# Two feed-forward layers: high weights times high and low input as one product of 512 columns

## The diff under test

In the second and third feed-forward (256 columns, "alone") the low input is laid beside the high one in the same tile, 512 columns for each chunk: in_high for the layer's input, act_both for the gated result. High weights then multiply both in one matmul of 512 columns into a whole bank; low weights times high input go, as before, as 256 columns into the bank's first half. A product is two matmuls in place of three. The bank's two halves are added on eviction: ScalarE copies the first half to SBUF (half_taken), VectorE adds the second to it; this is done for gate and for up, SiLU runs on the sum, and VectorE multiplies from SBUF. The down products' chunks are added to down_acc as 512 columns; ahead of the rest block one addition of 8 x 256 columns joins its halves. The rest block's down products stay three matmuls. The weights of these slots (from the third slot of a feed-forward on) are rounded by ScalarE, behind the up half's copy; VectorE keeps the subtraction. down_acc is cleared by GpSimd.

```diff
@@ -940,15 +942,17 @@
             round_dve(book, high, ring[:, at])
             low_dve(ring_part[:, at], ring[:, at], high).then_inc(sem("slot_split"), 1)
 
-        def slot_high_act(book, n, highs, fresh=False, used=None):
+        def slot_high_act(book, n, highs, fresh=False, used=None, i=None):
 
             if not fresh:
-                book.eng.wait_ge(sem("slots_used"), n if used is None else used)
-            book.eng.wait_ge(sem(f"slot_landed{n % RING}"), 16 * (n // RING + 1))
+                used = n if used is None else used
+                book.eng.wait_ge(sem("slots_used"), used if i is None else used + i * RING)
+            landed = 16 * (n // RING + 1)
+            book.eng.wait_ge(sem(f"slot_landed{n % RING}"), landed if i is None else landed + i * 16)
             nc.scalar.activation(highs[n], ring[:, n % RING * SLOT:(n % RING + 1) * SLOT], ACT.Copy)\
                 .then_inc(sem("slot_rounded"), 1)
 
-        def slot_low_dve(book, n, highs):
+        def slot_low_dve(book, n, highs, i=None):
             at = slice(n % RING * SLOT, (n % RING + 1) * SLOT)
             book.eng.wait_ge(sem("slot_rounded"), book.up("slot_rounded"))
             low_dve(ring_part[:, at], ring[:, at], highs[n]).then_inc(sem("slot_split"), 1)
...
@@ -1030,7 +1034,8 @@
                     t = slice(SEQ * s, SEQ * (s + 1))
                     if c:
                         book.eng.wait_ge(sem("in_high"), book.up("in_high"))
-                        ins = nc.vector.scalar_tensor_tensor(h_part[:, c - 1, t], hv[:, c - 1, t],
+                        low = h_part[:, c - 1, t] if sides == 2 else in_high[:, c - 1, SEQ:]
+                        ins = nc.vector.scalar_tensor_tensor(low, hv[:, c - 1, t],
                                                              shift(l, m, c - 1, s),
                                                              high[:, c - 1, t].bitcast(F32), ALU.add, ALU.subtract)
                 if c:
...
@@ -1104,6 +1109,15 @@
             w.t += tile is None
             w_high = (highs[n] if highs else slot_high[n % 2])[:, at:at + P]
             w_low = ring_part[:, n % RING * SLOT + at:n % RING * SLOT + at + P]
+            if both is not None:
+
+                whole = (out_ap, w_high, both)
+                half = (out_ap[:, 0:SEQ], w_low, both[:, 0:SEQ])
+                one, two = (whole, half) if start else (half, whole)
+                m = nc.tensor.matmul(*one, start=start, stop=False)
+                if first:
+                    m.then_inc(sem("slots_used"), 1)
+                return nc.tensor.matmul(*two, start=False, stop=stop)
             m = nc.tensor.matmul(out_ap, w_high, high, start=start, stop=False)
             if first:
                 m.then_inc(sem("slots_used"), 1)
...
@@ -1165,8 +1179,22 @@
                 if j == per - 1:
                     w.t += TILES
 
-        def ffn_block_pe(book, w, low, cols, nf, first_use=False, after=None):
+        def ffn_block_pe(book, w, low, cols, nf, first_use=False, after=None, rest=False):
             pair = []
+            alone = cols == SEQ
+            low = in_high[:, :, SEQ:] if alone else low
+            a_high, a_low = (act_both[:, :, 0:SEQ], act_both[:, :, SEQ:]) if alone else (act_high, act_low)
+
+            def up_product(b, k, tile=None):
+                return split_product(book, w, PS[b][:, :], in_high[:, k, 0:cols], low[:, k, 0:cols], k == 0, k == DC - 1,
+                                     tile=tile, both=in_high[:, k, :] if alone else None)
+
+            def down_product(b, k, tile=None):
+                merged = alone and not rest
+                return split_product(book, w, PS[b][:, 0:512 if merged else cols], a_high[:, k, 0:cols],
+                                     a_low[:, k, 0:cols], k == 0, k == nf - 1, tile=tile,
+                                     both=act_both[:, k, :] if merged else None)
+
             if first_use:
                 for _ in range(2):
                     pair.append(book.next_bank())
...
@@ -1195,8 +1221,7 @@
                     if group == 0:
                         book.eng.wait_ge(sem("act_split"), book.up("act_split"))
                     for b in banks:
-                        m = split_product(book, w, PS[b][:, 0:cols], act_high[:, k, 0:cols], act_low[:, k, 0:cols],
-                                          k == 0, k == nf - 1)
+                        m = down_product(b, k)
                         if k == nf - 1:
                             m.then_inc(full(b), 1)
             if after:
...
@@ -1207,11 +1232,71 @@
...
+                        m = down_product(b, k, at + k * DC // 2 + c - DC // 2)
                     m.then_inc(full(b), 1)
                     after(c, book.turn - 1)
                 w.t += nf * DC // 2
+
+        def slots_ahead(n, ahead):
+
+            return {at: slot_high[at % 2] for at in range(n + 2, n + ahead)}
+
+        def ffn_alone_act(book, nf, n, i, ahead, down_turns=DC):
+
+            highs = slots_ahead(n, ahead)
+            todo = list(highs)
+            def half_taken(into):
+                b = book.next_bank()
+                book.eng.wait_ge(full(b), book.filled())
+                nc.scalar.activation(into, PS[b][:, 0:SEQ], ACT.Copy).then_inc(sem("half_taken"), 1)
+
+            for f in range(nf):
+                half_taken(silu_buf[f % 2][:, SEQ:])
+                book.eng.wait_ge(*book.freed(book.turn - 1))
+                nc.scalar.activation(silu_buf[f % 2][:, 0:SEQ], silu_buf[f % 2][:, SEQ:], ACT.Silu)\
+                    .then_inc(sem("gated"), 1)
+                half_taken(act_buf[:, SEQ:])
+                if todo:
+                    slot_high_act(book, todo.pop(0), highs, i=i)
+            book.turn += down_turns
+            for at in todo:
+                slot_high_act(book, at, highs, i=i)
+
+        def ffn_alone_dve(book, nf, n, i, ahead, between=None, final=None, chunks=DC):
+
+            highs = slots_ahead(n, ahead)
+            todo = list(highs)
+
+            def halves_added(into):
+                b = book.next_bank()
+                book.eng.wait_ge(sem("half_taken"), book.up("half_taken"))
+                nc.vector.tensor_tensor(into, into, PS[b][:, SEQ:], ALU.add).then_inc(free(b), 1)
+
+            for f in range(nf):
+                halves_added(silu_buf[f % 2][:, SEQ:])
+                halves_added(act_buf[:, SEQ:])
+                book.eng.wait_ge(*book.freed(book.turn - 1))
+                book.eng.wait_ge(sem("gated"), book.up("gated"))
+                nc.vector.tensor_tensor(act_buf[:, 0:SEQ], silu_buf[f % 2][:, 0:SEQ], act_buf[:, SEQ:], ALU.mult)\
+                    .then_inc(sem("multiplied"), 1)
+                book.eng.wait_ge(sem("multiplied"), book.up("multiplied"))
+                high, low = act_both[:, f, 0:SEQ], act_both[:, f, SEQ:]
+                round_dve(book, high, act_buf[:, 0:SEQ])
+                low_dve(low, act_buf[:, 0:SEQ], high).then_inc(sem("act_split"), 1)
+                if todo:
+                    slot_low_dve(book, todo.pop(0), highs, i)
+                if between:
+                    between(f, i)
+            for c in range(chunks):
+                if todo and c % 4 == 0:
+                    slot_low_dve(book, todo.pop(0), highs, i)
+                b = book.next_bank()
+                book.eng.wait_ge(full(b), book.filled())
+                if final:
+                    final(c, b).then_inc(free(b), 1)
+                else:
+                    nc.vector.tensor_tensor(down_acc[:, c, :], down_acc[:, c, :], PS[b][:, :], ALU.add)\
+                        .then_inc(free(b), 1)
 
         def ffn_block_act(book, cols, nf, down_turns=DC):
             for f in range(nf):
...
@@ -1292,17 +1386,31 @@
             return between
 
         def ffn_dve(book, j, cols, keep, final=None, in_loop=None, in_rest=None):
+            alone = cols == SEQ
             with nc.vector.Fori(0, FFN_LOOPS) as i:
-                book.enter(i, 16, {"rounded": FB + SLOTS_BLOCK})
-                ffn_block_dve(book, cols, FB, FFN_AT[j], i, SLOTS_BLOCK + 2, in_loop)
+                if alone:
+                    book.enter(i, 16, {"gated": FB, "half_taken": 2 * FB, "slot_rounded": SLOTS_BLOCK, "multiplied": FB,
+                                        "rounded": FB})
+                    ffn_alone_dve(book, FB, FFN_AT[j], i, SLOTS_BLOCK + 2, in_loop)
+                else:
+                    book.enter(i, 16, {"rounded": FB + SLOTS_BLOCK})
+                    ffn_block_dve(book, cols, FB, FFN_AT[j], i, SLOTS_BLOCK + 2, in_loop)
                 book.leave(FFN_LOOPS)
             book.eng.wait_ge(*book.freed(book.turn - 1))
+            if alone:
+                nc.vector.tensor_tensor(down_acc[:, :, 0:SEQ], down_acc[:, :, 0:SEQ], down_acc[:, :, SEQ:], ALU.add)\
+                    .then_inc(sem("acc_whole"), 1)
+                book.eng.wait_ge(sem("acc_whole"), book.up("acc_whole"))
             for c in range(DC):
```

(54 more changed lines are left out.)

## What the kernel has to compute

```python
def swiglu(h, w_gate, w_up, w_down):
    return (jax.nn.silu(h @ w_gate) * (h @ w_up)) @ w_down

def dense_swiglu(x, w_gate, w_up, w_down):
    return (jax.nn.silu(x @ w_gate) * (x @ w_up)) @ w_down
```

## The kernel as it stood

| | |
|---|---|
| median of 3 runs (lowest to highest) | 2634.66 us (2633.25 to 2637.51) |
| the profiled execution, its span | 2633.57 us, 2631.3 us |
| TensorE matmul busy | 2526.7 us (96%), 16849 matmuls |
| TensorE weight load busy | 2155.9 us (82%) |
| VectorE busy | 1993.9 us (76%) |
| ScalarE busy | 1166.8 us (44%) |
| mean granted TensorE clock | 0.985 |
| chain that ended last: TensorE, VectorE, ScalarE | 91%, 5%, 2% |

### Profiler output for the unedited kernel

How to read it: one execution, slowest core, us unless ns; L and a number is a source line. 1 busy time by engine, 2 the same in 40 slices (tenths; PEclk the granted TensorE clock), 3 DMA queues, 4 the chain that set the end, 5 groups by cost and what they waited for, 6 DMA issues and landing times.

```text
span 2631.3 us, 42668 instructions
## 1 busy us (share of the span) xinstructions
PE 2526.7 (96%) x16849; PEld 2155.9 (82%) x16849; DVE 1993.9 (76%) x2454; ACT 1166.8 (44%) x1493; POOL 65.7 (2%) x101
## 2 busy tenths in 40 slices
PE   6999999999999999989999988999999999999998
PEld 3877888888779999677998787888888888888886
DVE  4958777778536886657878756888888888889887
ACT  4354100003421002343003455777777777777776
POOL 0100100000000000000001000000000000000000
PEclk9999999999989999999999898999999999999999
DMA  8714544443315554122544321999899989999996
GB/s 339 284 73 161 192 168 167 167 167 115 110 49 212 176 186 158 73 95 101 189 176 155 118 90 59 375 366 374 334 374 365 377 332 375 364 352 357 366 372 250
DMA packets 90392, 599.64 MB, mean 228 GB/s; under 512 B 9728, under 2 KB 12800, under 8 KB 23552
## 3 DMA queue, kind: packets, MB, share of 16 engines
q1 hardware_dynamic: 77280, 543.20, 54.9%
q0 software_dynamic: 12960, 54.26, 5.8%
HBM read 596.37 MB, written 1.05 MB: 227 GB/s over the span
## 4 chain that ended last, share of the span: by engine, by line
PE 91%; DVE 5%; ACT 2%; DMA 1%; issue 1%; SPq 0%; DVEq 0%; ACTq 0%
PE bank L1107 13%; PE bank L1111 12%; PE bank L1110 12%; PE bank L2189 8%; PE bank L2193 8%; PE bank L2192 8%; PE bank L2224 4%; PE bank L2220 4%; PE bank L2223 4%; PE bank L505 4%; PE bank L1375 1%; ACT arena L1397 1%; PE bank L1354 1%; PE bank L521 1%; DMA ring<-in_stream 1%
## 5 line engine op out<-in xcount | busy, mean ns | idle before, releaser
L929 DVE TENSOR_TENSOR ring_part<-ring,arena_part 128x2048 fp32r<-128x2048 f32 (+1 forms) x482 | 1081.3, 2274 | 23.7 <-ACT arena_part L948 9.1
L2499 ACT ACTIVATE arena_part<-ring 128x2048 fp32r<-128x2048 f32 x339 | 647.1, 1920 | 191.6 <-DMA ring<-in_stream 191.0
L1107 PE MATMUL bank<-arena_part 128*128 128x256 f32 (+1 forms) x2184 | 697.2, 319 | 19.5 <-DVE h_part L929 6.2
L1111 PE MATMUL bank<-arena_part,ring_part 128*128 128x256 f32 (+1 forms) x2184 | 692.6, 317 | 0.0
L1110 PE MATMUL bank<-h_part,arena_part 128*128 128x256 f32 (+1 forms) x1656 | 524.7, 317 | 0.0
L1107 PEld LDWEIGHTS bank<-arena_part 128*128 128x128 f32 x2184 | 415.9, 190 | 56.2 <-issue 23.1
L1111 PEld LDWEIGHTS bank<-arena_part,ring_part 128*128 128x128 f32 x2184 | 416.0, 190 | 27.6
L2189 PE MATMUL bank<-arena_part,h_part 128*128 128x512 f32 x896 | 354.1, 395 | 0.0
L2193 PE MATMUL bank<-arena_part,h_part 128*128 128x512 f32 x896 | 349.6, 390 | 0.0
L2192 PE MATMUL bank<-ring_part,h_part 128*128 128x512 f32 x896 | 348.9, 389 | 0.0
L1110 PEld LDWEIGHTS bank<-h_part,arena_part 128*128 128x128 f32 x1656 | 315.5, 191 | 20.2
(11 more groups left out here) (342 smaller groups left out, 2926.4 us busy)
## 6 DMA issues: line engine op xcount, KB each, us to landing
ring<-in_stream SPq DMA_DIRECT2D x515, 1024.0 KB, 4.9
arena<-in_ada_stream POOLq DMA_DIRECT2D x80, 512.0 KB, 4.6
consts<-in_small POOLq DMA_DIRECT2D x1, 2800.0 KB, 11.4
arena<-in_c_rows POOLq DMA_DIRECT2D x2, 1024.0 KB, 6.1
arena<-in_ab_bias POOLq DMA_DIRECT2D x1, 2048.0 KB, 10.1
arena<-in_t_bias POOLq DMA_DIRECT2D x1, 2048.0 KB, 8.3
x_stream<-in_x_t SPq DMA_DIRECT2D x1, 1024.0 KB, 7.6
x_stream<-in_ctx_t SPq DMA_DIRECT2D x1, 1024.0 KB, 9.5
```

The source lines that it names most:

```text
L929: return nc.vector.tensor_tensor(low, value, high.bitcast(F32), ALU.subtract)
L1107: m = nc.tensor.matmul(out_ap, w_high, high, start=start, stop=False)
L1111: return nc.tensor.matmul(out_ap, w_low, high, start=False, stop=stop)
L2499: nc.scalar.activation(high, ring[:, where], ACT.Copy).then_inc(sem("moe_high"), 1)
```

## Expected

TensorE was taken to bound the second and third feed-forward; a gain of 12.6 us against losses of 22 to 25 us from the longer ScalarE-VectorE loop was called about 9 us slower: 2643 us, range 2628 to 2658.

## Timing with the edit

The edit cost 0.67% of the run time.

| | before | after |
|---|---|---|
| median of 4 runs | 2634.88 us | 2652.57 us |
| ratio, 95% interval | | 1.0067 [1.0055, 1.0078] |
| span of the profiled execution | 2631.3 us | 2650.8 us |
| TensorE matmuls, busy | 16849, 2526.7 us | 15825, 2528.6 us |
| VectorE busy | 1993.9 us | 1981.0 us |

The change makes the kernel 17.7 us slower, 0.67%. There are 1,024 matmuls fewer, VectorE has less to do, and the time still grows.

What follows compares the result with a forecast made beforehand.

Steps and rivals of the forecast that it cites:

- TensorE sets the end in these layers: Second and third feed-forward: TensorE bounds the time, never pausing in a window of 100 us.
- the pairs save only the fixed part of a matmul: Second and third feed-forward: a tile falls from 0.359 to 0.346 us, saving 12.6 us over 2 x 512 merged tiles.
- the chain through both engines fits within a block: VectorE and ScalarE handoffs per slot: 5.3 us, just under TensorE's slot of 5.54 us.
- VectorE's additions and ScalarE's part don't fit in at its end: Block ends: third slot ready at 12.5 us, wanted at 11.1; 1.4 us four times per feed-forward, 11 us.
- perhaps a microsecond in the first block: First block of the loop: may lose another microsecond.
- the rest block waits 5 to 6 us longer in each layer: Before the rest block: third slot's subtraction about 7 us late, so 5 to 6 us more, twice.
- The lateness of 1.7 us: Rest block, kernel before: its third slot's subtraction already ends about 1.7 us late.
- -12.6 and 22 to 25: Second and third feed-forward: 12.6 us gained by pairs against 22 to 25 us lost to waits.
- The rival that ScalarE's rounding is the culprit: Follow-up experiments' rival, changed layers: ScalarE's rounding as such costs; rounding alone would give 2645 us or more; no chance given.
- The way in which the change might have been faster: Overlapping handoffs leave only half the rest block's wait; pairs' 12.6 us mostly kept, about 2627 us; faster 0.17.

## Afterwards

### Why the prediction was right, and where its sum was off

The main cause of the 17.7 us: TensorE waits for VectorE's subtraction of the low weights, because adding the halves on eviction lengthened the chain on which VectorE and ScalarE take turns before a slot is ready. It waits ten times for about a microsecond at the third slot of a block, and for 7.0 and 6.5 us instead of 1.9 and 1.3 before the two rest blocks. With the same work and only the order on VectorE changed, the accumulator's additions, four at a time, ahead of the slot's subtraction instead of behind it, the kernel took 2638.15 us instead of 2652.57.

- *That TensorE sets the end in these layers, and that the pairs save only the fixed part of a matmul:* right. Three matmuls took 0.359 us a tile and a pair 0.350, with no pause in either stretch. The size was off: the prediction priced the 512-column matmul at the 0.226 us of the first feed-forward and so the pair at 0.346. Over 1,024 tiles the saving is 10.0 us, not 12.6 (by the prediction's own prices it would even be 13.3).
- *That the chain through both engines fits within a block, but that VectorE's additions and ScalarE's part don't fit in at its end:* right, TensorE waits at no slot but the third. Predicted were 1.4 us at four places in each layer and perhaps a microsecond in the first block. Read from the starts of the matmuls, with the slower matmuls right behind a wait counted in, it is 1.2 to 1.3 us at the four and 1.05 in the first block, about 12.3 us for both layers. With the additions moved all of these waits were gone but the first blocks', whose cause was not tested.
- *That the rest block waits 5 to 6 us longer in each layer:* right, 5.1 us in both, 10.2 in all. (The lateness of 1.7 us that the prediction started from can't be read in the rows of VectorE alone that it named; TensorE's wait in the kernel before was 1.9 and 1.3 us.) Moving the four additions away shortened the second layer's wait from 7.0 to 4.5 us, and leaving out the join of the halves as well shortened it to 2.2 us: it is VectorE's queue of work ahead of the subtraction.
- *What the sum lacked:* the clock. With the long waits the granted clock fell to 1.2 GHz, and the first 22 to 24 of the rest block's products came every 0.213 us instead of 0.120, which cost 2.2 and 2.35 us. With TensorE kept busy through the wait by matmuls whose results nobody reads, the clock stayed up and the 48 products took 6.0 us instead of 8.15; that kernel was slower for all that, 2657.3 us, because the filling was longer than the wait. The Trainium skill, "TensorE: Matmul & The Clock Gate", section "What's actually happening", says that the array's clock has two levels, 1.2 GHz and 2.4 GHz, and that activity decides between them; the rows here agree, with 256 columns in 0.213 and 0.120 us, and with a clock that stayed up when TensorE was kept busy.

Put together: -10.0 + 12.3 + 10.2 + 4.6 = 17.1 us, against 17.3 measured in the two layers. The prediction had -12.6 and 22 to 25, which is 9.4 to 12.4 us slower; it called that about 9 and so forecast the low end of its own sum. Its direction and its mechanism hold, and so does the size of the waits, 22.5 us. The difference is in the main 2.6 us of saving too much and 4.6 us of clock that it left out.

The rival that ScalarE's rounding is the culprit fell: with ScalarE rounding alone and no pairs the kernel took 2633.71 us, the same as before, and with the pairs but VectorE rounding it took 2684.68. ScalarE's rounding helps the pairs; what it can't make up for is the halves. The way in which the change might have been faster, handoffs that overlap so well that only half the rest block's wait remains, did not come about in this order of work. With the additions ahead and the join left out, a kernel that leaves out part of the computation, it came to 2632.61 us, as fast as before and not to the 2627 us that this way had been priced at: the clock still fell. With TensorE kept busy in the short waits as well it took 2632.96 us against 2635.78 of the kernel before, a gain that only just stands clear of the noise.

Open: the two profiled executions differ by 19.5 us, the layers by 17.3, the medians by 17.7. By the places in the traces the kernel after began the second layer 1.2 us earlier, lost 1.0 between the two layers and 2.3 behind the third. There it shows one more stretch at the low clock, 1443.60 to 1448.20 at 0.63, where the kernel before had 1.00; whether that comes of the change was not tested.

### What to carry to other kernels

Fewer instructions on the engine that sets the end are worth only their fixed part when the columns stay the same: here 10 ns a tile. Work that is added to eviction is paid for where two other engines hand it to and fro: count the time from "slot free" to "slot ready" along both engines' program orders and hold it against the time that TensorE takes for a slot, at the block's ends above all; busy shares (VectorE 75%, ScalarE 50%) say nothing of it. When such a chain is too long, look first at what is ready early and stands behind something that has to wait: turning round four additions and a subtraction gave back 14 of 18 us. That brought the kernel back to within 0.15% of the one before, not below it.

### What was not expected

With the additions moved and the join left out, the clock fell to 1.2 GHz after a wait of only 2.2 us (eight products came at the full clock, and over the first 7.7 us it was 0.56), while in the kernel before it stayed at 1.00 behind waits of 1.9 and 1.3 us; a wait costs more than its length when the matmuls behind it run at half the rate.

A matmul of 256 columns that is not in the fast format shows as two records, here 0.21 us apart (56 records of 28 instructions in 11.9 us): the number of records is not the number of instructions.

In the loops of the two changed layers ScalarE loads its function tables twice in every pass, before the first copy and again before the first SiLU (groups of ScalarE, kernel after: busy us, mean ns, idle before):

```profile
L1251 ACT ACT_TABLE_LOAD x10 | 12.8, 1283 | 0.2
L1256 ACT ACT_TABLE_LOAD x10 | 12.8, 1283 | 0.2
```

Here both fall into time in which ScalarE would wait for VectorE, as at the third block's start, where VectorE gets to the gate half only at 885.94:

```profile
881.33 1.28 ACT L1251 ACT_TABLE_LOAD   x1
882.62 0.39 ACT L1251 ACTIVATE arena<-bank 128x256 f32<-128x256 f32 x1
883.02 1.28 ACT L1256 ACT_TABLE_LOAD   x1
886.39 0.42 ACT L1256 ACTIVATE arena<-arena 128x256 f32<-128x256 f32 x1 [2.08 <-DVE arena L1273]
```
